# Hybrid decoder block on eight cores: four moves in the order of loads, query gating, key products and the attention gate

### What does this kernel compute?

```python
h = rms_norm(x, norm_w)
p = h @ w_in
(qa, ka, va, za, qi, ki, wi, qb, kb, vb, zb, bb, ab, ga, gb) = split_columns(p)
# branch a: each query keeps the 256 best causal keys by an indexer score
ya = sparse_attention(rms_norm(qa), rms_norm(ka), va, qi, ki, wi, rel_bias)
ya = (ya * silu(za)) @ w_proj_a
# branch b: gated DeltaNet over chunks, states carried from chunk to chunk
qg, kg, vg = split(silu(causal_depthwise_conv(concat([qb, kb, vb]), conv_w)))
o_b = gated_delta_rule(l2_norm(qg), l2_norm(kg), vg, g, beta)
yb = (rms_norm(o_b) * silu(zb)) @ w_proj_b
m = sigmoid(ga) * ya + sigmoid(gb) * yb
return x + m @ w_out
```

### Which lines change?

It moves the branch loads `first` two slots later and `second` one slot later, behind the weight loads of that slot. It puts silu and square of the own queries ahead of ScalarE's reading of the last projection fill and keeps the square in `raw_q`; the first new values then wait for the normed own queries. The norm of the attention queries is split in two, with its second part behind the logarithms of the own queries. Each key product follows its root at once. The gate's transpose stands behind both halves of the last mix.

```diff
@@ projections, on_sync
-            if n == plan.slots - 4:
-                loads.second(sp)
             if n == plan.slots - 3:
+                loads.second(sp)
                 loads.new(sp)
@@
             if n == H + KA:
                 ...
                     sp.dma_start(lanes[:, b], src).then_inc(lanes_loaded, 16)
+            if n == H + KA + 2:
                 loads.first(sp)
@@ projections, on_scalar
+        def gate_queries():
+            act.wait_ge(qb_conved, CONV)
+            nc.scalar.activation(yq[:], yq[:], ACT.Silu).then_inc(yq_step, 1)
+            act.wait_ge(yq_step, 1)
+            nc.scalar.activation(raw_q[:, :, 0:P], yq[:], ACT.Square).then_inc(yq_step, 1)
         for key in fills[EARLY_FILLS:]:
             what = key[0]
+            if key == fills[-1]:
+                gate_queries()
@@ branches_plan
-    head = [[("gate_queries",), ("q_norm",)], [("own", 0)], both("qs", True, "own") + [("own_queries",)]] + [[("vtr", 0, g)] for g in range(3)] + [[("turn_x", 0), ("own", 1)]]
-    head += [[("row",), ("vtr", 1, 0)], [("vtr", 1, 1)], [("ksq", 0), ("vtr", 1, 2)], [("qT",), ("own", 2), ("ksq", 1)]]
+    head = [[("q_square",)], [("own", 0)], both("qs", True, "own") + [("q_norm",)]] + [[("vtr", 0, g)] for g in range(3)] + [[("turn_x", 0), ("own", 1)]]
+    head += [[("own_queries",), ("row",), ("vtr", 1, 0)], [("vtr", 1, 1)], [("ksq", 0), ("vtr", 1, 2)], [("qT",), ("own", 2), ("ksq", 1)]]
@@
-    head += [[("kexp", f), ("band", f)] + ([("knorm", f - 1)] if f else []) for f in range(KA)]
+    head += [[("kexp", f), ("knorm", f), ("band", f)] for f in range(KA)]
@@
-            head += [[("knorm", KA - 1)]] if p == 1 else []
@@
-    head += [[("gate",), ("gturn",)], [("mix", PAIRS - 1, 0)], [("mix", PAIRS - 1, 1)], [("gated",)]]
+    head += [[("gate",), ("mix", PAIRS - 1, 0)], [("mix", PAIRS - 1, 1)], [("gturn",)], [("gated",)]]
@@ branches
-    q_square = band[:, 4:8].rearrange("p a (b i) -> p (a b) i", i=P)
+    q_square = raw_q[:, :, 0:P]
@@ branches, on_scalar
-        def gate_queries():
-            act.wait_ge(made, 2)
-            ...
         def log_queries(_, g):
             wait_filled(act, ("qs", _, g))
+            if g == 0:
+                act.wait_ge(made, 2)
@@
         def new_values(t, g):
             act.wait_ge(vn_made, step_no(t, g))
+            if t == 0 and g == 0:
+                act.wait_ge(q_normed_own, 1)
@@
+        def q_square_sums():
+            nc.scalar.activation(aq_square, qa[:], ACT.Square).then_inc(aq_step, 1)
         def q_norm():
-            nc.scalar.activation(aq_square, qa[:], ACT.Square).then_inc(aq_step, 1)
             act.wait_ge(aq_added, 1)
@@ branches, on_vector
+        def q_square_sums():
+            dve.wait_ge(aq_step, 1)
+            nc.vector.tensor_reduce(aq_total[:], ...).then_inc(aq_added, 1)
         def q_norm():
-            dve.wait_ge(aq_step, 1)
-            nc.vector.tensor_reduce(aq_total[:], ...).then_inc(aq_added, 1)
```

More of the change, by code:

```diff
@@ L395, in __init__ @@
         self.y = [sem(f"y_saved{i}") for i in range(plan.Y)]
-        self.x, self.inverse, self.step, self.qb_conved = (sem(n) for n in ("x_saved", "inverse_ready", "step", "qb_conved"))
+        self.x, self.inverse, self.step, self.qb_conved, self.yq_step = (
+            sem(n) for n in ("x_saved", "inverse_ready", "step", "qb_conved", "yq_step"))
         self.filled, self.read_act, self.read_dve = (sem(n) for n in ("filled", "read_act", "read_dve"))
@@ L530, in projections @@
         sem(n) for n in ("decay_act", "decay_dve", "scored", "solved", "lanes_ready"))
-    step, qb_conved, first_tap = saves.step, saves.qb_conved, sem("first_tap")
+    step, qb_conved, yq_step, first_tap = saves.step, saves.qb_conved, saves.yq_step, sem("first_tap")
     picked_out, summed, logged, u_weighed = (sem(n) for n in ("picked_out", "summed", "logged", "u_weighed"))
@@ L587, in on_sync @@
                 loads.tables(sp)
-            if n == plan.slots - 4:
+            if n == plan.slots - 3:
                 loads.second(sp)
-            if n == plan.slots - 3:
                 loads.new(sp)
@@ L1108, with branches @@
 JOBS_BY_DVE = ("row", "vtr", "qT", "Y5", "Z", "ZT", "at", "logit", "band", "ya")
-def branches(nc, keep, place, tables, banks, saves, consts, decay, own_decay, yq, hidden, qa, gdn_norm_w, rel_bias, table, q_norm_w, k_norm_w, dram, gT, oT, last_w, weights, h_own):
+def branches(nc, keep, place, tables, banks, saves, consts, decay, own_decay, yq, hidden, qa, gdn_norm_w, rel_bias, table, q_norm_w, k_norm_w, dram, gT, oT, last_w, weights, h_own, raw_q):
     whole, neg_here, to_end, norm_k, inv_k, out_weight = decay
@@ L1156, in branches @@
         "x_turned", "ks_made", "rhs_made", "vn_made", "v_new", "skv_made", "s_kept"))
-    yq_step, wq_ready, o_made, o_kept, o_step, o_summed, o_scaled = (sem(n) for n in (
-        "yq_step", "wq_ready", "o_made", "o_kept", "o_step", "o_summed", "o_scaled"))
+    yq_step = saves.yq_step
+    wq_ready, o_made, o_kept, o_step, o_summed, o_scaled = (sem(n) for n in (
+        "wq_ready", "o_made", "o_kept", "o_step", "o_summed", "o_scaled"))
     aq_step, aq_added, q_scaled, k_squared, k_ready, k_normed, negated, exped, mixed_up, mixed_step = (
@@ L1361, in sum_queries @@
             pe.wait_ge(yq_step, 2)
-            nc.tensor.matmul(out[:], ones, q_square[:, 4 * g:4 * g + 4].rearrange("p h i -> p (h i)"),
+            nc.tensor.matmul(out[:].rearrange("p (h i) -> p h i", i=P), ones, q_square[:, 4 * g:4 * g + 4],
                              start=True, stop=True).then_inc(filled, 1)
@@ L1588, in own_queries @@
             dve.wait_ge(yq_step, 3)
-            nc.vector.tensor_tensor(yq[:], yq[:], q_square[:], ALU.mult).then_inc(q_normed_own, 1)
+            nc.vector.tensor_tensor(yq[:], yq[:], q_square, ALU.mult).then_inc(q_normed_own, 1)
         def turn_x(t):
@@ L1675, in bias_row @@
             nc.vector.tensor_copy(row_sb[:], bank_of(("row",))[0:H, 0:NBIAS]).then_inc(read_dve, 1)
+        def q_square_sums():
+            dve.wait_ge(aq_step, 1)
+            nc.vector.tensor_reduce(aq_total[:], aq_square.rearrange("p (h d) -> p h d", d=DH), AX.X, ALU.add).then_inc(aq_added, 1)
         def q_norm():
             per_head = lambda ap: ap.rearrange("p (h d) -> p h d", d=DH)
-            dve.wait_ge(aq_step, 1)
-            nc.vector.tensor_reduce(aq_total[:], per_head(aq_square), AX.X, ALU.add).then_inc(aq_added, 1)
             dve.wait_ge(nw_loaded, 64)
@@ L1752, in on_vector @@
         walk({"ya": gate_a, "own_queries": own_queries, "turn_x": turn_x, "vt": values, "at": own_decays, "KS": right_sides,
-              "SKV": keep_state, "outputs": outputs, "out_norm": out_norm, "row": bias_row, "vtr": keep_values, "q_norm": q_norm,
+              "SKV": keep_state, "outputs": outputs, "out_norm": out_norm, "row": bias_row, "vtr": keep_values, "q_square": q_square_sums, "q_norm": q_norm,
               "qT": keep_queries, "band": keep_band, "logit": masked_max, "gate": weigh_gate,
@@ L1767, in keep_own @@
             act.dma_start(dram[what][:, 2 * P * n:2 * P * n + 2 * P], band[:, i]).then_inc(saves.stage[slot], 16)
-        def gate_queries():
-            act.wait_ge(made, 2)
[L1771 to L1774, removed]
         def log_queries(_, g):
             wait_filled(act, ("qs", _, g))
-            nc.scalar.activation(q_square[:, 4 * g:4 * g + 4].rearrange("p h i -> p (h i)"), bank_of(("qs", _, g))[:], ACT.Ln,
+            if g == 0:
+                act.wait_ge(made, 2)
+            nc.scalar.activation(q_square[:, 4 * g:4 * g + 4], bank_of(("qs", _, g))[:].rearrange("p (h i) -> p h i", i=P), ACT.Ln,
                                  bias=eps[:, 0:1]).then_inc(read_act, 1)
@@ L1782, in own_queries @@
             read(act, ("qs", "own", 1))
-            nc.scalar.activation(q_square[:], q_square[:], ACT.Exp, scale=-0.5, bias=eps[:, 1:2]).then_inc(yq_step, 1)
+            nc.scalar.activation(q_square, q_square, ACT.Exp, scale=-0.5, bias=eps[:, 1:2]).then_inc(yq_step, 1)
         def keys(t, g):
@@ L1886, in keep_gate @@
             nc.scalar.activation(gateT[:].rearrange("p f i -> p (f i)"), bank_of(("gturn",))[:], ACT.Copy).then_inc(read_act, 1)
-        walk({"own": keep_own, "gate_queries": gate_queries, "qs": log_queries, "own_queries": own_queries, "kt": keys, "VN": new_values, "Y6": keep_y6, "W6": keep_w6,
-              "QS": weigh_queries, "out_norm": out_norm, "oT": keep_outputs, "q_norm": q_norm,
+        walk({"own": keep_own, "qs": log_queries, "own_queries": own_queries, "kt": keys, "VN": new_values, "Y6": keep_y6, "W6": keep_w6,
+              "QS": weigh_queries, "out_norm": out_norm, "oT": keep_outputs, "q_square": q_square_sums, "q_norm": q_norm,
               "ksq": square_keys, "ksum": log_keys, "kexp": root_keys, "exp": exp, "turnp": keep_probs,
@@ L2074, in hybrid_layer @@
```

(2 more changed lines are left out.)

### Where does the old version spend its time?

One profiled execution on the slowest core, in us unless ns is written; L12 is line 12 of the kernel. 1 busy time (PEld: TensorE's weight loads), 2 busy tenths in 40 slices (PEclk: granted clock), 3 DMA queues, 4 the chain that ended last, 5 costly groups with the idle time before them and its releaser, 6 DMA issues.

```text
span 627.0 us, 11086 instructions; the slowest of 8 cores (614.8 to 627.0 us)
## 1 busy us (share of the span) xinstructions
PE 585.8 (93%) x4387; PEld 525.4 (84%) x4387; DVE 438.2 (70%) x684; ACT 293.8 (47%) x626; POOL 176.1 (28%) x118
## 2 busy tenths in 40 slices
PE   3698999999999999999999996988999899999997
PEld 2597899999999999999999995975777678888643
DVE  3922459988986799988999999605647767754510
ACT  6636544666866751123322431157556465573600
POOL 1872209533432222222334334100205411111000
PEclk9999999999999999999999997999999989997999
DMA  7955019556758555893552179784887525581950
GB/s 185 304 130 146 7 52 296 192 131 189 256 127 281 148 156 120 206 247 114 147 147 72 47 243 246 200 226 157 200 180 159 110 52 112 106 276 39 318 214 33
DMA packets 153862, 103.03 MB, mean 164 GB/s; under 512 B 62308, under 2 KB 142396, under 8 KB 153740
## 3 DMA queue, kind: packets, MB, share of 16 engines
q1 hardware_dynamic: 136548, 82.04, 50.3%
q10 hardware_dynamic: 17264, 20.29, 9.4%
HBM read 80.04 MB, written 22.00 MB: 163 GB/s over the span
## 4 chain that ended last, share of the span: by engine, by line
PE 78%; issue 5%; DMA 5%; ACT 5%; POOL 3%; DVE 2%; SPq 1%; ACTq 0%; DVEq 0%; POOLq 0%
PE bank L98 15%; PE bank L100 14%; PE bank L99 14%; PE bank L107 12%; PE bank L1986 4%; PE bank L729 3%; DMA own_raw<-in_w_in 3%; PE bank L1473 2%; PE bank L1480 2%; PE bank L1560 2%; DMA xt<-in_x_hist 2%; POOL branch_space L1338 2%; PE bank L715 1%; PE bank L1545 1%; PE bank L1460 1%
## 5 line engine op out<-in xcount | busy, mean ns | idle before, releaser
L98 PE MATMUL bank<-h_high,w_high 128*128 128x352 f32 (+3 forms) x600 | 196.7, 328 | 0.0
L100 PE MATMUL bank<-h_high,w_low 128*128 128x352 f32 (+3 forms) x600 | 193.0, 322 | 0.0
L99 PE MATMUL bank<-h_low,w_high 128*128 128x352 f32 (+3 forms) x600 | 192.8, 321 | 0.0
L98 PEld LDWEIGHTS bank<-h_high,w_high 128*128 128x128 f32 (+1 forms) x600 | 112.6, 188 | 1.5 <-ACT early_free L784 1.0
L99 PEld LDWEIGHTS bank<-h_low,w_high 128*128 128x128 f32 (+1 forms) x600 | 112.7, 188 | 0.5
L100 PEld LDWEIGHTS bank<-h_high,w_low 128*128 128x128 f32 (+1 forms) x600 | 112.4, 187 | 0.2
L945 DVE SCALAR_TENSOR_TENSOR early_free<-early_free,cw 128x1040 f32<-128x1040 f32 x48 | 87.4, 1820 | 11.1 <-ACT early_free L822 10.0
L784 ACT ACTIVATE early_free<-bank 128x352 f32<-128x352 f32 (+3 forms) x77 | 32.5, 450 | 113.0 <-PE bank L100 98.7
L622 POOL CAST w_high<-w_raw 128x1024 fp32r<-128x1024 f32 x24 | 26.6, 1110 | 175.9 <-PE bank L100 170.1
L107 PE MATMUL bank<-own_raw,h_own 128*128 128x256 f32 x256 | 60.2, 390 | 6.8 <-DMA own_raw<-in_w_in 5.1
L624 POOL TENSOR_TENSOR w_low<-w_raw,w_high 128x1024 fp32r<-128x1024 f32 x24 | 62.1, 2589 | 2.0
(11 more groups left out here) (233 smaller groups left out, 939.8 us busy)
## 6 DMA issues: line engine op xcount, KB each, us to landing
own_raw<-in_w_in SPq DMA_DIRECT2D x22, 1024.0 KB, 12.0
w_raw<-in_w_in SPq DMA_DIRECT2D x24, 512.0 KB, 9.8
y_dram<-early_free ACTq DMA_DIRECT2D x16, 576.0 KB, 4.4
early_free<-grow_dram SPq DMA_DIRECT2D x8, 576.0 KB, 6.9
U_dram<-early_free ACTq DMA_DIRECT2D x8, 576.0 KB, 4.5
branch_space<-y_dram SPq DMA_DIRECT2D x9, 512.0 KB, 5.6
branch_space<-y_dram SPq DMA_DIRECT2D x36, 128.0 KB, 5.2
xt<-in_x_hist SPq DMA_DIRECT2D x8, 512.0 KB, 7.9
```

The costliest lines, as they stand in the source:

```text
L98: nc.tensor.matmul(out, w_high, x_high, start=(k == 0), stop=False)
L99: nc.tensor.matmul(out, w_high, x_low, start=False, stop=False)
L100: last = nc.tensor.matmul(out, w_low, x_high, start=False, stop=(k == len(ws) - 1))
```

### How fast was the old version?

| what | value |
|---|---|
| median time of 3 runs | 631.97 us |
| time of the profiled execution | 628.93 us |
| span of its slowest core (core 1) | 627.0 us; the eight cores 614.8 to 627.0 us |
| granted clock, mean of a core | 0.978 to 0.992 |
| PE (TensorE) busy | 585.8 us, 93% |
| DVE (VectorE) / ACT (ScalarE) / POOL (GpSimd) busy | 438.2 / 293.8 / 176.1 us |
| chain that ended last | PE 78%, issue 5%, DMA 5%, ACT 5%, POOL 3%, DVE 2% |
| own weight load (own_raw), 1024 KB, issue to landing | 12.0 us, median of 22 |

### What was predicted before the run?

It took TensorE to bound the kernel, short of work in a few places with half clock behind each. The terms 7.4 + 3 + 2 + 2.5, about 15 us, less 3 us, gave 620 us, range 612 to 628.

### Did it help?

The kernel now needs 3.5% less time.

| what | before | after |
|---|---|---|
| time, median | 631.92 us (4 runs, 628.28 to 633.22) | 609.14 us (4 runs, 608.5 to 609.47) |
| ratio | | 0.9647, 95% interval 0.9606 to 0.9688 |
| time of the profiled execution | 628.93 us | 608.5 us |
| spans of the eight cores | 614.8 to 627.0 us | 602.2 to 606.5 us |

The kernel is 22.8 us faster, 3.5%.

The account below looks back on a forecast made before the run.

Parts of the forecast that it names:

- The load of own weights: Inside the projections: 5.1 us of waiting and 2.35 us of slow clock behind it all come back, 7.4 us.
- The branches' start: Start of the branches: earlier silu and square and two fewer table loads could free 4.1 and about 1.7 us; counted 3.
- The discount: Start of the branches: only 3 us counted, because the next own-weight load starts after an earlier product and gets less cover.
- The key products: Middle of the branches: bias logits wait 1.6 us for a late key product; with the slow stretch behind it, 2 us.
- The gate: At the end: transpose waits 2.3 us, about 0.6 stays; state products take 3.46 us against 1.98; counted 2.5 us.
- The deduction for other cores: Whole kernel: other cores are 0.1 to 12 us shorter and may lack the large wait, so 3 us are taken off.
- the rival: At the branches, TensorE arrives 7 us earlier, idles for late own weights and keys, clock drops: about 634 us; slower, 0.05.

### Why the prediction had the direction and missed the size

The main cause of the gain of 22.8 us is that the change removes or shortens waits of TensorE in four places, and with them the stretches at half clock behind these waits. TensorE's idle time fell from 18.9 to 7.4 us, and the time lost to a low clock from 9.4 to 0.9 (means of the cores). These figures are from the profiled executions, which are 20.4 us apart; the medians of all executions are 22.8 us apart. Each part was put back alone. With the branch loads back in their old places the projections took 340.2 us instead of 333.75. With the own queries' work in its old order the branches' start took 47.9 us again instead of 42.45. With the key products in their old order the middle of the branches took 102.95 us instead of 94.65. With the gate's transpose ahead of the last mix again the end took 22.1 us instead of 20.7, where it had been 25.85 before the change. So the first two are shown in kind and size, the last two in kind; their sizes depend on what stands around them.

- **The load of own weights.** The prediction expected 5.1 us of wait and 2.35 of slow clock back, 7.4 in all. Right: on that core the projections shrank from 341.2 to 333.7 us, and with both loads put back the cores took 335.0 to 342.2 us. The reason was right too. Before, the queue of that core stood 31.4 us for the store of y ahead of the branch loads, and issued the load of own weights at 367.65 us; after, it issues the same load at 340.79.

```profile
SPq L1199 <- DMA y_dram<-early_free: 31.4, 1, 31.4
```

  How much a core lost before followed its wait and its clock: 335.7 us with a wait of 1.7 us at full clock, 341.2 with 5.1 us and a fall.
- **The branches' start.** It saw 5.8 us and counted 3, because the next own weights would come late. The waits it meant were there before on the core it read: 2.4 us for the square of the own queries and 1.7 us for their logarithms.

```profile
PE bank L1362 <- ACT branch_space L1774: 2.4, 1, 2.4
```

  After the change the first is gone and the second takes 0.3 us. The discount was wrong: all eight cores gained 5.4 to 5.5 us, and no own product waited for a DMA. The load for the third late own product was issued at 410.44 us and the product began at 422.08; own loads landed in 6.8 to 11.7 us in this stretch. With silu and square alone put back the start took 46.3 us, which is 3.85 of the gain; with the order of the norms put back as well it took 1.6 us more.
- **Table loads.** Before, ScalarE's timeline has five in this stretch, of 1.28 us each; after, three, the first hidden ahead of the last projection fill. The Trainium skill, ScalarE: Activation LUTs, section What ACT_TABLE_LOAD costs, gives about 1283 ns for the load, which the trace shows. It adds a drain of about 1380 ns per switch. The rows of before, in the order of time, show no such time: the load starts 0.02 us after the activations ahead of it have ended (416.59 + 2.17), and the silu 0.01 us after the load.

```profile
416.59 2.17 ACT L1791 ACTIVATE branch_space<-bank,to_end 128x128 f32<-128x128 f32 x8 [0.40 <-PE bank L1376]
418.78 1.28 ACT L1772 ACT_TABLE_LOAD   x1
420.07 1.06 ACT L1772 ACTIVATE yq<-yq 128x1024 f32<-128x1024 f32 x1
```

  After the change the same work, on the core of the page, ends before the last fill is read:

```profile
403.31 1.28 ACT L856 ACT_TABLE_LOAD   x1 [0.39 <-ACT stage L785]
404.61 1.06 ACT L856 ACTIVATE yq<-yq 128x1024 f32<-128x1024 f32 x1
405.70 1.06 ACT L858 ACTIVATE raw_q<-yq 128x1024 f32<-128x1024 f32 x1
406.66 0.43 ACT L785 ACTIVATE stage<-bank 128x336 f32<-128x336 f32 x1
```
- **The key products.** It expected 2 us, from a wait of 1.6 us of the bias logits for a late key product and the slow clock behind it. The middle shrank by 3.0 us (median; 2.1 on the core that the rows came from). That the 2 us were nearly met is luck, for the 3.0 us are a balance of larger terms. On a core with nearly the same wait for X in both (3.1 and 3.0 us), the middle took 103.6 us with only the key order put back and 96.5 with the new key order and an empty group that keeps the old interleaving of attention and recurrence. That is about 7 us, of which 3.7 are idle time (mostly two groups of logits that wait 1.6 and 1.7 us) and 3.4 low clock. Both waits of the logits were there before the change too; the second, of 0.9 to 1.7 us, was not counted. In the changed kernel part of the gain is given back: one product of the recurrence waits 0.5 to 2.0 us for a load of X, for which only two cores waited before (0.9 and 1.1 us), and on three cores of die 0 the clock falls behind it. Why this load is late was not isolated: SyncE issues it behind eight loads of the bias band and one of U, while TensorE arrives earlier.
- **The gate.** It counted 2.5 us, from a wait of 2.3 us of which 0.6 would stay, and a group of state products of 3.46 us against 1.98. These two terms make 3.2 us, not 2.5, and the end shrank by 5.15. The wait fell as said (idle time 3.1 to 1.2 us). The low clock was undercounted: one group of products showed 1.5 us of it, while 3.4 us were lost on each of the five cores that fell fully, the one it was read from among them. Before, two cores kept full clock and took 22.7 and 22.8 us, the five 25.8 or 25.9. With only the gate put back the wait was 1.8 us instead of 2.3, the clock held on seven of eight cores, and the end took 22.1 us. So most of the clock's part came back without the new order of the gate; which of the other moves keeps the clock up there was not isolated. The attention jobs that moved one place up against the recurrence, which the prediction did not price, make 1.1 us of the end: with the empty group it took 21.8 us.
- **The deduction for other cores.** It took 3 us off because other cores "may lack the large wait". All had part of it (1.7 to 5.5 us of wait for own weights), and all had the other three: every core's end and start shrank, and the smallest span fell by 12.6 us (614.8 to 602.2). The time is the slowest core's, and the slowest one had all four.

The step of the prediction that failed is the sizing of three terms of its sum. The start of the branches was counted at 3 us of the 5.8 seen, for a late load of weights that no row showed, and gave 5.4. The half clock behind the gate was counted at 0.8 us of the 2.5 and lost 3.4. And 3 us were taken off for cores that might lack the large wait, where the slowest core lacked none of the parts. The sum was 15 us, then 12, where the stretches of the core it was read from shrank by 7.5 + 5.4 + 2.1 + 5.1 = 20.1 us. That core also reached its first wide own product 2.1 us earlier after the change (74.3 to 72.2 us), which no part of the change explains; together this is its 22.2 us of span. The kinds of wait were right in all four places. The 7.4 us of the loads were right in size as well; the 2 us of the middle were met by luck. That new waits would take the gain back was the rival; only the load of X did so, with 0.5 to 2.0 us of wait and up to 3.4 us of low clock.

The parts don't add up stage by stage. Put back singly, they lengthen their own stages by 6.45 us (loads), 5.45 (queries), 8.3 + 1.1 (keys, middle and end) and 1.4 (gate), 22.7 together, against 6.0 + 5.45 + 3.0 + 5.15 = 19.6 between before and after. Projections and start agree; in the middle 8.3 stands against 3.0, largely because the wait for X is longer than before, and at the end 2.5 against 5.15, because the clock held there when only one part was put back. That the totals lie close is a coincidence.

### What carries over to other kernels?

Where TensorE bounds the kernel and one wait of about 2 us is seen, price it as the wait plus the time that the granted clock shows as lost in the whole stretch behind it (here 3.4 us, where the first group of products showed 1.5), and look at all cores, since some fall to half clock and others don't. Take a discount off such a sum only where a row shows the wait that would replace it. An engine that is off the critical path and serves two chains in one order (here GpSimd, values and keys) is worth checking for the job that stands behind another chain's wait: that order was worth about 7 us, behind waits of 3.3 us on TensorE. Before a single execution is set against another, compare cores in which the other waits are equal: the same comparison without that gave 10.45 us.

### What did the runs show of the hardware?

- Waits of 2.3 and 2.4 us were often followed by half clock, and not always. Before the change a wait of 2.3 us at the gate was followed by it on six of eight cores; a wait of 1.8 us at the same place in another order on one of eight; a wait of 1.4 us (the bias row) in the changed kernel on none. But waits for X of 1.5 and 2.0 us in the changed kernel were followed by it on three cores, and one of 1.7 us was not. The wait alone doesn't decide: one core had a wait of 3.0 us for own weights and still ran the next sixteen products in 3.69 us, another had one of 2.4 us and took 5.38.
- The two levels show in the same products: 3.45 us against up to 6.22 for sixteen own products, 1.98 against 3.46 for sixteen state products. The Trainium skill, TensorE: Matmul & The Clock Gate, Part 1, describes a gate that passes half or all of the pulses, by how busy the array has been; the granted clocks and these pairs agree with two levels.
- The time lost to the clock, 9.4 us of the mean core before, was half of the idle time that went with it, 18.9 us. It is in no list of waits: it appears as busy time, and on the slowest core TensorE's busy time fell from 585.8 to 578.6 us with the same 4387 products.
